# Low parts of weight chunks by an accumulating transfer in block two of a three-block layer stack

## The chip, the core and the metric

The kernel runs on one core of one Trainium2 chip. The metric is the device time of one execution in microseconds (us), the median of several runs; lower is better. A core has five engines that run their own instruction streams and meet at semaphores: TensorE (PE in the profile; its weight loads are PEld), VectorE (DVE), ScalarE (ACT), GpSimd (POOL) and SyncE (SP). Transfers run on 16 DMA engines beside them.

## What is computed

Three transformer-like blocks in a row on 256 tokens of width 2048, all in float32. Block two is the one concerned:

```python
u = jnp.einsum('bsd,dc->bsc', x, w_in[l])
conv_out = conformer_conv_group(u[..., :CONV_CH], u[..., CONV_CH:c0], ...)
gdn_out = gated_deltanet_group(u[..., c0:c1], u[..., c1:c2], u[..., c2:c3], u[..., c3:], ...)
mix = jnp.einsum('bsm,md->bsd', jnp.concatenate([conv_out, gdn_out], axis=-1), w_out[l])
x = layer_norm(alpha * x + mix, ln1_g[l], ln1_b[l])
gu = jnp.einsum('bsd,df->bsf', x, w_gate_up[l])
hid = jax.nn.silu(gu[..., :D_FF]) * gu[..., D_FF:]
ffn = jnp.einsum('bsf,fd->bsd', hid, w_down[l])
x = layer_norm(alpha * x + ffn, ln2_g[l], ln2_b[l])
```

One input projection feeds a depthwise convolution over 31 tokens and a gated delta rule with 8 heads; an output projection joins them; a feed-forward part follows.

## The kernel before

**Two parts for each number.** TensorE multiplies in a rounded form of float32 (`F32R`). To keep the result close to float32, each operand is split: the high part is the value rounded, the low part is the value less its high part. A product is then three matmuls: high by high, high by low, low by high (`products`, L704 to L708).

**Chunks and the ring.** All weights of the three blocks stream through a ring of 4 slots (`RING`). A chunk is 256 rows by 512 columns of a weight matrix, 512 KB, laid out as 128 partitions by 1024 numbers. The plan (`plan_weights`) numbers all 1124 chunks in the order in which they are used; chunk g goes through slot g mod 4 of three buffers: `ring` (as loaded), `w_hi` and `w_lo`. For one chunk:

- SyncE (`load`, L577 to L583) waits until the slot's earlier chunk has its low part (`lo_ready`), then issues the load. It issues the loads one after another, in the plan's order.
- ScalarE (`split`, L1528 to L1542) waits for the load, and for TensorE to have done with the slot's earlier chunk (`w_used`), copies `ring` to `w_hi`, which rounds (L1539), and signals `hi_ready`.
- VectorE (`split`, L2251 to L2264) waits for `hi_ready`, subtracts `w_hi` from `ring` into `w_lo` (the instruction is recorded at L2196, the line of its helper `tt`), and signals `lo_ready`.
- TensorE (`chunk`, L710) waits for `lo_ready` and does the chunk's matmuls. Its first matmul of a chunk signals that the chunk before it is done with (`w_used`).

ScalarE and VectorE make the chunks three ahead of TensorE (`AHEAD`, in `splits`). GpSimd (L690 on) sets up a few tables at the start of the kernel and does nothing after that.

**The order of work in block two.** The stages of the weights are cvg0 and cvg1 (inputs of the convolution, chunks 328 to 359), qkv (6 tiles of 512 columns with 8 chunks each, 360 to 407), z (2 tiles, 408 to 423), wout2 (4 tiles, 424 to 455), then gu and down2. A qkv chunk is 24 matmuls of 256 columns, the chunks of z and wout2 are 12 of 512 columns.

The convolution, the short convolutions, the gates and the delta rule run between the chunks of cvg1, qkv, z and wout2. They are cut into numbered steps by a table written by hand (`Slots`); each of the three engines has a generator `second_mixers` and takes one step after each half of a chunk (`next(side)`). Steps meet each other at semaphores, so a step that is late on one engine can hold another, and the chunks that come after the step in that engine's stream wait with it. On VectorE the taps of the convolution (recorded at L2202, the helper `stt`) are most of these steps.

Of the kernel before, what the change touches and what calls it, by code (L numbers as in the profile page):

```python
# [10 lines left out]
ALU = mybir.AluOpType  # L11
ACT = mybir.ActivationFunctionType
# [9 lines left out]
RING = 4  # L22
# [143 lines left out]
def plan_weights():  # L166

    first = [("aqk", 2), ("av", 2), ("bq", 2), ("bkv", 1), ("cqk", 4), ("cv", 2), ("ag", 2), ("bg", 2),
             ("cg", 2), ("merge", 12), ("wo", 4)]
    second = [("cvg0", 2), ("cvg1", 2), ("qkv", 6), ("z", 2), ("wout2", 4),  # L170
              ("gu", 2 * D_FF2 // TW), ("down2", 4)]
    third = [("qkm", 3), ("qi", 1), ("vm", 2), ("qkc", 2), ("vc", 1), ("qka", 3), ("va", 2), ("om", 2),
             ("wout3", 4), ("up3", D_FF3 // TW), ("down3", 4)]
    order = first + second + third
    tiles, plan, widths, landed, u0 = [0, 0], {}, [], [], 0
    for name, n in order:
        chunks = {"down2": D_FF2 // P // CH, "down3": D_FF3 // P // CH}.get(name, KT // CH)
        plan[name] = Section(n, chunks, len(widths), tiles, u0)
        total = n * (chunks + BW // P // CH) if name == "merge" else n * chunks
        for c in range(total):  # L180
            widths.append(WIDTHS.get(name, TW))
            before = landed[-RING] if len(landed) >= RING else 0
            landed.append(before + 16)
        if name == "merge":
            tiles = [t + n for t in tiles]
        else:
            tiles[u0] += (n + 1) // 2
            tiles[1 - u0] += n // 2
            u0 = (u0 + n) % 2
    return plan, widths, landed  # L190
# [23 lines left out]
def build(nc, I, out):  # L214
    plan, widths, landed = plan_weights()
    ctx = ExitStack()
    with ctx:
        free = [-(-nc.sbuf_base // 32) * 32]

        def sb(name, shape, dt=F32, at=None):  # L220

            if at is None:
                at = free[0]
                free[0] += -(-4 * int(np.prod(shape[1:])) // 32) * 32
            return nc.alloc_sbuf_tensor_at(name, shape, dt, offset=at)

        def sem(name):
            return ctx.enter_context(nc.semaphore(name))
# [4 lines left out]
        ring = sb("ring", [P, RING, CH, TW])  # L233
        w_hi = sb("w_hi", [P, RING, CH, TW], F32R)
        w_lo = sb("w_lo", [P, RING, CH, TW], F32R)
# [50 lines left out]
        def lodges(g, more):  # L286

            return isinstance(more, int) and g + more * RING in lodged

        def weights_of(g, more):  # L290

            return lodged[g + more * RING] if lodges(g, more) else (w_hi[:, g % RING], w_lo[:, g % RING])

        def area(at, *shape, of=arena):
            n = int(np.prod(shape))
            assert at + n <= ARENA, (at, shape)
            v = of[:, at:at + n]
            if len(shape) == 2:
                v = v.rearrange("p (a b) -> p a b", b=shape[1])
            elif len(shape) == 3:  # L300
                v = v.rearrange("p (a b c) -> p a b c", b=shape[1], c=shape[2])
            return v
# [18 lines left out]
        hi_ready = [sem(f"hi_ready{s}") for s in range(RING)]  # L321
        lo_ready = [sem(f"lo_ready{s}") for s in range(RING)]
        w_used = [sem(f"w_used{s}") for s in range(RING)]
        xh_ready, y_hi_ready, y_split = sem("xh_ready"), sem("y_hi_ready"), sem("y_split")
        y_part = sem("y_part")
        h_primed_hi, h_primed = sem("h_primed_hi"), sem("h_primed")
# [58 lines left out]


        y1 = area(0, 24, S)
        sig = ln_gb[:, 0, 0:2 * TW].rearrange("p (t n) -> p t n", t=2)
        m_tok = ln_gb[:, 0, 2 * TW:4 * TW].rearrange("p (t n) -> p t n", t=2)
        m_tok_r = ln_r[:, 2 * TW:4 * TW].rearrange("p (t n) -> p t n", t=2)  # L390
        m_bias = ln_gb[:, 1, 0:3 * TW].rearrange("p (b n) -> p b n", b=3)
        a_qk, a_v = area(6144, 8, S), area(8192, 2, BW)
        a_b, a_e = area(10240, 4, S), area(11264, 2, 4, S)
        a_qe, a_ke = area(13312, 2, 4, S), area(15360, 2, 4, S)
        a_sq, a_rn = area(13312, 8, S), area(15360, 4, S)
# [294 lines left out]
        @block.gpsimd  # L690
        def _(pool):
            n = Count()
            pool.iota(posi.bitcast(I32), [[1, P]], base=0, channel_multiplier=0).then_inc(pool_made, 1)
            pool.iota(posj.bitcast(I32), [[0, P]], base=0, channel_multiplier=1).then_inc(pool_made, 1)

            pool.memset(table[:], 0.0).then_inc(pool_made, 1)
            pool.memset(a_at, 0.0).then_inc(pool_made, 1)
            pool.memset(area(13312, 16, S), 0.0).then_inc(pool_made, 1)

        @block.tensor  # L700
        def _(pe):
# [813 lines left out]
        def _(act):  # L1515
            n = Count()
# [11 lines left out]
            def split(g, more=0, rows=None):  # L1528

                s, width = g % RING, TW  # L1530
                if isinstance(more, int):
                    g, more = g + more * RING, 0
                    if g >= len(widths):
                        return
                    width = widths[g]
                act.wait_ge(w_landed[s], landed[g] + more * 16)
                if g >= RING and not lodges(g, more):
                    act.wait_ge(w_used[s], g // RING + more)
                last = act.activation(weights_of(g, more)[0][:, :, 0:width], ring[:, s, :, 0:width], ACT.Copy)  # L1539
                if rows is not None:  # L1540
                    last = act.activation(h_hi[:, s], hid[:, rows:rows + CH, :], ACT.Copy)
                last.then_inc(hi_ready[s], 1)  # L1542

            def splits(sec, u, it, hidden=False, before=None, side=None, every=1, halves=False, final=False, normed=False):

                for c in range(AHEAD, AHEAD + sec.chunks):
                    if before is not None:
                        before(c - AHEAD)
                    split(sec.chunk(u, c), sec.more(it), c % sec.chunks * CH if hidden and not (final and c >= sec.chunks) else None)
                    if side is not None and (c - AHEAD) % every == every - 1:  # L1550
                        next(side)
                        if halves:
                            next(side)
                if normed:
                    ln_root(0)
# [232 lines left out]
            for g in range(AHEAD):  # L1788
                split(g)
                if g == 0:  # L1790
                    take_x(range(2))
# [38 lines left out]
            for j in range(4):  # L1830
                for b in range(3):
                    g, more = sec.first + b * MERGE + AHEAD, j * (3 * MERGE // RING)
# [259 lines left out]
            for t, u, it in tiles_of(act, sec, True):  # L2092
                splits(sec, u, it, before=None if t else turned_conv(1), side=side, halves=True)
                act.wait_ge(tile_done[u], sec.taken(t)[1])
                if t >= 2:
                    act.wait_ge(conv2_done, 2 * t - 2)
                last = act.activation(c_raw[:, u, :, RP:RP + S], ps[:, 2 * u:2 * u + 2, :].rearrange("p a (c s) -> p (a c) s", c=2),
                                      ACT.Copy)
                if t >= 4:
                    link(last)  # L2100
                    for c in range(4):
                        last = act.activation(c_qkv[:, 4 * t + c], c_raw[:, u, c, 0:S], ACT.Copy, scale=scw[:, 0, 4 * t + c:4 * t + c + 1])
# [84 lines left out]
        def _(dve):  # L2187
            n = Count()
# [6 lines left out]
            def tt(o, a, b, op):  # L2195
                return dve.tensor_tensor(o, a, b, op)  # L2196
# [54 lines left out]
            def split(g, more=0, rows=None):  # L2251

                s, width = g % RING, TW
                if isinstance(more, int):
                    g, more = g + more * RING, 0
                    if g >= len(widths):
                        return
                    width = widths[g]
                dve.wait_ge(hi_ready[s], g // RING + 1 + more)
                hi, lo = (v[:, :, 0:width] for v in weights_of(g, more))  # L2260
                last = tt(lo, ring[:, s, :, 0:width], hi.bitcast(F32), ALU.subtract)
                if rows is not None:
                    last = tt(h_lo[:, s], hid[:, rows:rows + CH, :], h_hi[:, s].bitcast(F32), ALU.subtract)
                last.then_inc(lo_ready[s], 1)  # L2264
# [551 lines left out]
            for g in range(AHEAD):  # L2816
                split(g)
                if g == 0:
                    take_x(range(2))
# [58 lines left out]
            for j in range(4):  # L2878
                for b in range(3):
# [22 lines left out]
                    if b:  # L2902
                        dve.wait_ge(tile_free[branch], sec.tiles[branch] + it + 1)
                        last = tt(m_tok, m_tok, sig, ALU.add)
# [357 lines left out]
```

## Time and profile before

| | us |
|---|---|
| median of 3 runs | 3340.86 |
| the runs | 3338.77 to 3341.61 |
| the profiled execution's own time | 3337.49 |
| its span (first to last instruction) | 3335.6 |
| TensorE busy | 3305.1 |
| VectorE busy | 2153.4 |
| ScalarE busy | 1646.6 |

The mean clock granted to TensorE is 0.998 of full speed. The busy time of an engine is the time in which at least one of its instructions runs. Matmuls are pipelined and their ends are modelled, so their mean durations overlap: 12 matmuls of 0.39 us follow each other in less than 3 us. A row of waits names who was idle, before which line, and whose instruction ended the idle time. Loads are listed with the time from their issue to their landing.

### The profile page before, as it was taken

How to read it: one execution, taken by the hardware profiler on the slowest of the kernel's cores; microseconds unless marked ns; L12 is line 12 of the kernel's file. 1: busy time of each engine (PE TensorE's matmuls, PEld its weight loads, DVE VectorE, ACT ScalarE, POOL GpSimd, SP SyncE). 2: the span in 40 equal slices, each digit the busy share in tenths (PEclk: the TensorE clock that was granted, in tenths of full speed). 3: DMA queues.
4: the chain of work that ended last, by engine and by line, in shares of the span. 5: the costliest groups of instructions: out<-in, count | busy, mean ns of one | idle time of the engine just before them, and what ended most of it. 6: DMA issues, size and time to landing. Idle time of an engine off the chain costs nothing.

```text
span 3335.6 us, 46189 instructions
## 1 busy us (share of the span) xinstructions
PE 3305.1 (99%) x18224; PEld 2793.5 (84%) x18224; DVE 2153.4 (65%) x2807; ACT 1646.6 (49%) x2000; POOL 6.3 (0%) x9
## 2 busy tenths in 40 slices
PE   9999999999999999999999999999999999999998
PEld 7887888888888987888888888898898888888886
DVE  6867655555577997654444577778775644457766
ACT  4445544444445566344444455544554445555554
POOL 0000000000000000000000000000000000000000
PEclk9999999999999999999999999999999999999999
DMA  6554566666655633666656655555446565565554
GB/s 205 155 177 152 158 197 197 198 200 202 217 174 170 182 116 114 211 188 190 190 187 193 207 196 195 181 160 182 158 149 218 164 195 188 182 210 201 193 193 157
DMA packets 324323, 608.86 MB, mean 183 GB/s; under 512 B 28381, under 2 KB 42719, under 8 KB 322872
## 3 DMA queue, kind: packets, MB, share of 16 engines
q1 hardware_dynamic: 318360, 587.62, 55.4%
q10 hardware_dynamic: 5792, 18.88, 1.5%
q8 instruction: 118, 1.93, 0.2%
q14 instruction: 53, 0.43, 0.0%
HBM read 604.32 MB, written 2.10 MB: 182 GB/s over the span
## 4 chain that ended last, share of the span: by engine, by line
PE 95%; DVE 3%; ACT 1%; DMA 1%; issue 0%; SPq 0%; ACTq 0%; DVEq 0%
PE ps L706 27%; PE ps L708 26%; PE ps L707 26%; PE ps L742 7%; PE ps L750 3%; DVE xtok L2202 1%; DVE w_lo L2196 1%; DVE arena L2202 1%; DMA ring<-in_w_in 1%; PE ps L721 0%; PE ps L986 0%; PE ps L957 0%; PE ps L932 0%; PE ps L956 0%; PE ps L969 0%
## 5 line engine op out<-in xcount | busy, mean ns | idle before, releaser
L2196 DVE TENSOR_TENSOR w_lo<-ring,w_hi 128x1024 fp32r<-128x1024 f32 (+2 forms) x1124 | 1354.2, 1209 | 1044.5 <-ACT w_hi L1539 865.5
L1539 ACT ACTIVATE w_hi<-ring 128x1024 fp32r<-128x1024 f32 (+2 forms) x1124 | 1171.6, 1047 | 1416.2 <-PE ps L706 1255.1
L706 PE MATMUL ps<-w_hi,x_both 128*128 128x512 f32 (+1 forms) x2248 | 881.0, 392 | 1.6 <-DVE x_both L2196 1.6
L708 PE MATMUL ps<-w_hi,x_both 128*128 128x512 f32 (+1 forms) x2248 | 866.4, 385 | 0.0
L707 PE MATMUL ps<-w_lo,x_both 128*128 128x512 f32 (+1 forms) x2248 | 865.9, 385 | 0.0
L706 PEld LDWEIGHTS ps<-w_hi,x_both 128*128 128x128 f32 x2248 | 422.3, 188 | 89.7 <-issue 10.9
L708 PEld LDWEIGHTS ps<-w_hi,x_both 128*128 128x128 f32 x2248 | 422.3, 188 | 82.5
L707 PEld LDWEIGHTS ps<-w_lo,x_both 128*128 128x128 f32 x2248 | 422.8, 188 | 76.8
L706 PE MATMUL ps<-w_hi,h_hi 128*128 128x512 f32 x864 | 336.2, 389 | 0.0
L707 PE MATMUL ps<-w_lo,h_hi 128*128 128x512 f32 x864 | 336.1, 389 | 0.0
L708 PE MATMUL ps<-w_hi,h_lo 128*128 128x512 f32 x864 | 336.1, 389 | 0.0
L742 PE MATMUL ps<-x_both,w_hi 128*128 128x512 f32 x1000 | 250.8, 393 | 0.2
L742 PEld LDWEIGHTS ps<-x_both,w_hi 128*128 128x128 f32 x1000 | 179.8, 189 | 32.9 <-DVE x_both L2196 0.5
L706 PEld LDWEIGHTS ps<-w_hi,h_hi 128*128 128x128 f32 x864 | 162.2, 188 | 34.0 <-DVE h_lo L2196 0.3
L708 PEld LDWEIGHTS ps<-w_hi,h_lo 128*128 128x128 f32 x864 | 162.2, 188 | 34.0
L707 PEld LDWEIGHTS ps<-w_lo,h_hi 128*128 128x128 f32 x864 | 162.2, 188 | 33.1
L706 PE MATMUL ps<-w_hi,y_hi 128*128 128x512 f32 x448 | 174.7, 390 | 0.0
L708 PE MATMUL ps<-w_hi,y_lo 128*128 128x512 f32 x448 | 174.4, 389 | 0.0
L707 PE MATMUL ps<-w_lo,y_hi 128*128 128x512 f32 x448 | 174.3, 389 | 0.0
L706 PE MATMUL ps<-x_both,w_hi 128*128 128x256 f32 x584 | 168.0, 288 | 0.0
L708 PE MATMUL ps<-x_both,w_lo 128*128 128x256 f32 x584 | 165.1, 283 | 0.1
L707 PE MATMUL ps<-x_both,w_hi 128*128 128x256 f32 x584 | 165.1, 283 | 0.0
(387 smaller groups left out, 3057.0 us busy)
## 6 DMA issues: line engine op xcount, KB each, us to landing
ring<-in_w_in SPq DMA_DIRECT2D x416, 512.0 KB, 3.6
ring<-in_w_down SPq DMA_DIRECT2D x216, 512.0 KB, 4.6
ring<-in_w_gate_up SPq DMA_DIRECT2D x176, 512.0 KB, 3.4
ring<-in_w_up SPq DMA_DIRECT2D x128, 512.0 KB, 4.2
ring<-in_w_out SPq DMA_DIRECT2D x64, 512.0 KB, 4.7
ring<-in_w_branch SPq DMA_DIRECT2D x36, 512.0 KB, 4.0
ring<-in_w_in SPq DMA_DIRECT2D x48, 384.0 KB, 3.0
ring<-in_w_o SPq DMA_DIRECT2D x32, 512.0 KB, 4.5
```

The source lines that it names most:

```text
L706: first = pe.matmul(out, left[0], right[0], start=start, stop=False)
L707: pe.matmul(out, left[0], right[1], start=False, stop=False)
L708: return first, pe.matmul(out, left[1], right[0], start=False, stop=stop)
L742: first = pe.matmul(ps[:, at + e, :], hi[:, k, e * P:(e + 1) * P], x_both[:, c * CH + k].rearrange("p h s -> p (h s)"), start=(c == 0 and ...
L750: last = pe.matmul(ps[:, at + e, 0:S], lo[:, k, e * P:(e + 1) * P], x_hi[:, c * CH + k, :], start=False, stop=(c == chunks - 1 and k == CH ...
L1539: last = act.activation(weights_of(g, more)[0][:, :, 0:width], ring[:, s, :, 0:width], ACT.Copy)
L2196: return dve.tensor_tensor(o, a, b, op)
L2202: return dve.scalar_tensor_tensor(o, a, s, b, op0, op1, **kw)
```

## The change

For every second chunk of qkv, of z and of the first two tiles of wout2 (40 chunks, numbers 360, 362, ... 438), the low part is made in another way. ScalarE, after rounding the chunk to `w_hi`, makes a second copy with the scale −1 into `w_lo`, and only then signals `hi_ready`. GpSimd waits for that signal, issues a transfer from `ring` to `w_lo` that adds to what `w_lo` holds, waits until it has landed, and signals `lo_ready`. VectorE skips these chunks. All else stays: the other chunks, the order of the loads, the steps between the chunks.

```diff
@@ -291,6 +291,9 @@
             return lodged[g + more * RING] if lodges(g, more) else (w_hi[:, g % RING], w_lo[:, g % RING])
 
+        by_transfer = {g for name, n in (("qkv", 6), ("z", 2), ("wout2", 2))
+                       for g in range(plan[name].first, plan[name].first + n * plan[name].chunks, 2)}
+
@@ -321,6 +324,7 @@
         w_used = [sem(f"w_used{s}") for s in range(RING)]
+        lo_landed = sem("lo_landed")
@@ -696,6 +700,12 @@
             pool.memset(area(13312, 16, S), 0.0).then_inc(pool_made, 1)
+            for i, g in enumerate(sorted(by_transfer)):
+                s = g % RING
+                pool.wait_ge(hi_ready[s], g // RING + 1)
+                pool.dma_start(w_lo[:, s], ring[:, s], accum_op=ALU.add).then_inc(lo_landed, 16)
+                pool.wait_ge(lo_landed, 16 * (i + 1))
+                pool.sem_inc(lo_ready[s], 1)
@@ -1537,6 +1547,8 @@
                 last = act.activation(weights_of(g, more)[0][:, :, 0:width], ring[:, s, :, 0:width], ACT.Copy)
+                if isinstance(more, int) and g in by_transfer:
+                    last = act.activation(w_lo[:, s], ring[:, s], ACT.Copy, scale=-1.0)
@@ -2256,6 +2268,8 @@
                     width = widths[g]
+                    if g in by_transfer:
+                        return
```

The first of the 40 is rounded as TensorE reaches the end of cvg1, the last as it is in wout2's second tile.

## Rows read from the trace of the kernel before

**Rows 1.** The page: span, busy us (share of the span) and instructions of each engine.

```profile
span 3335.6 us, 46189 instructions
PE 3305.1 (99%) x18224; PEld 2793.5 (84%) x18224; DVE 2153.4 (65%) x2807; ACT 1646.6 (49%) x2000; POOL 6.3 (0%) x9
```

**Rows 2.** The page: the chain that ended last, its shares by engine.

```profile
PE 95%; DVE 3%; ACT 1%; DMA 1%; issue 0%; SPq 0%; ACTq 0%; DVEq 0%
```

**Rows 3.** Stretches of 50 us in block two: busy time by engine.

```profile
core 0: us, PE busy (x) PEld busy (x) DVE busy (x) ACT busy (x) POOL busy (x), PEclk, DMA share, GB/s
1087.00:1137.00 50.00, 50.00 (x423) 48.91 (x422) 49.79 (x96) 26.20 (x30) 0.00 (x0) 1.00 0.63 186
1137.00:1187.00 50.00, 49.68 (x408) 48.31 (x406) 49.32 (x94) 29.50 (x37) 0.00 (x0) 1.00 0.51 148
1187.00:1237.00 50.00, 47.32 (x896) 44.13 (x896) 46.90 (x93) 31.98 (x50) 0.00 (x0) 1.00 0.43 124
1237.00:1287.00 50.00, 45.37 (x814) 35.24 (x801) 45.71 (x93) 26.51 (x48) 0.00 (x0) 1.00 0.38 109
```

**Rows 4.** Waits from 1060 to 1420 us: who waited for whom, us, times, longest.

```profile
engine line waited for: us in total, times, longest us
ACT w_hi L1539 <- PE ps L706: 99.1, 62, 3.2
...
PE ps L1265 <- ACT arena L1983: 1.9, 1, 1.9
...
PE ps L1366 <- DVE arena L3077: 1.1, 1, 1.1
```

**Rows 5.** Stretches of block two, ScalarE's roundings (L1539) alone: us, busy (count).

```profile
core 0: us, ACT busy (x), PEclk, DMA share, GB/s
...
1068.00:1160.00 92.00, 32.26 (x32) 1.00 0.62 183
1160.00:1238.00 78.00, 18.85 (x18) 1.00 0.42 124
1238.00:1318.00 80.00, 16.77 (x16) 1.00 0.34 105
1318.00:1362.00 44.00, 16.81 (x16) 1.00 0.68 237
```

**Rows 6.** Timeline of ScalarE in qkv: start, us, what ran, [idle before, releaser].

```profile
1096.74 1.06 ACT L1539 ACTIVATE w_hi<-ring 128x1024 fp32r<-128x1024 f32 x1 [1.09 <-PE ps L706]
1099.62 1.06 ACT L1539 ACTIVATE w_hi<-ring 128x1024 fp32r<-128x1024 f32 x1 [1.82 <-PE ps L706]
1102.50 1.06 ACT L1539 ACTIVATE w_hi<-ring 128x1024 fp32r<-128x1024 f32 x1 [1.82 <-PE ps L706]
```

**Rows 7.** Groups from 1070 to 1330 us: count, busy us, mean ns, idle before.

```profile
L2196 DVE TENSOR_TENSOR w_lo<-ring,w_hi 128x1024 fp32r<-128x1024 f32 x68 | 83.0, 1223 | 8.7 <-ACT w_hi L1539 8.1 <-DVE arena L2196 0.2
...
L1539 ACT ACTIVATE w_hi<-ring 128x1024 fp32r<-128x1024 f32 x68 | 71.4, 1055 | 61.6 <-PE ps L706 61.6
```

**Rows 8.** A stretch of 10 us: busy time by engine (columns as in rows 3).

```profile
1180.00:1190.00 10.00, 8.12 (x71) 7.51 (x71) 8.44 (x16) 9.57 (x16) 0.00 (x0) 1.00 0.40 118
```

**Rows 9.** Waits of SyncE's queue over the whole kernel.

```profile
SPq L583 <- DVE w_lo L2196: 2257.3, 899, 9.8
```

**Rows 10.** Landing times: of ring loads from 1080 to 1430 us, and median of 1 MB loads.

```profile
DMA to landing us min/median/max: 3.3/3.8/10.9
...
ln_gb<-in_ln_g ACTq DMA_DIRECT2D x5, 1024.0 KB, 7.2
ln_gb<-in_ln_b ACTq DMA_DIRECT2D x5, 1024.0 KB, 10.0
```

**Rows 11.** Transfers from 1062 to 1330 us: queue (packets, MB, share), loads (median landing).

```profile
q1 hardware_dynamic: 19060, 36.74, 46.1%
...
ring<-in_w_in SPq DMA_DIRECT2D x62, 512.0 KB, 3.7
```

## The prediction, made before the changed kernel was run

> **What bounds the kernel now.** I read the busy times first, then the chain that ended last, then stretches of block two. TensorE is busy 3305.1 of 3335.6 us [rows 1], and 95% of the chain is TensorE's [rows 2]: whatever lightens another engine can return only time in which TensorE stands idle. In the part that the change touches, VectorE is nearly full: 49.79 of 50 us, 49.32, 46.90 and 45.71 in four stretches in a row [rows 3]. The same rows show what that costs TensorE: it is busy 50.00, 49.68, 47.32 and 45.37 us, so idle 0.32 + 2.68 + 4.63 = 7.63 us from 1137 to 1287. That is the whole prize for block two's middle. The waits say that it isn't all VectorE's: TensorE's longest there, 1.9 us, ended with ScalarE, and the next, 1.1 us, with VectorE [rows 4].
>
> How much room do the weights have? ScalarE rounds one chunk per chunk of TensorE, so its roundings count chunks [rows 5]: 32 in 92 us from 1068 to 1160 (2.88 us each, and in the timeline they start 2.88 us apart [rows 6]), 18 in 78 us (4.33), 16 in 80 us (5.0), 16 in 44 us (2.75). The rounding of a chunk begins as TensorE begins the chunk three ahead of it, which the timeline shows as 1.82 us of waiting for TensorE and then 1.06 us of work. So a low part has three chunk times to get ready (8.6 us at 2.88), and its ring slot has four (11.5 us) for load, rounding and low part together.
>
> **The change, part by part.** The 40 transferred chunks are numbers 360 to 438, every second one: 24 of the qkv stage, 8 of z, 8 of the first half of wout2. As weights are made three chunks ahead, about 32 chunk times fall into the fast early stretch, 18 and 16 into the slow middle ones, and 12 into wout2 at 2.75.
>
> Removed: 40 subtractions of 1.223 us on VectorE [rows 7], 49 us. From 1068 to about 1160 that gives nothing: TensorE has no idle time there to give back, so VectorE's free time turns into waiting for ScalarE. In the middle some 17 of them (21 us) go from a VectorE that sets the pace, and the return is between nothing and the 7.63 us of idle time. I take 4: about half, since the 1.9 us wait belongs to ScalarE, and the steps of the mixer still wait on each other across engines.
>
> Added on ScalarE: 40 negated copies at the length of the rounding, 1.055 us [rows 7], 42 us. They lie in its 1.82 us of waiting per chunk [rows 6], and it has 99.1 us of such waiting in the region [rows 4]. Only from 1180 to 1190, where it is busy 9.57 of 10 us [rows 8], is that cover gone; one or two copies there cost TensorE up to 2 us, which is in the halving above. But the copies move the signal: high part and negative are both done 2.1 us after the start, not 1.06.
>
> Added on GpSimd: 40 times wait, issue, wait for landing, signal. GpSimd does 9 instructions, 6.3 us, in the whole kernel [rows 1], set-up work at its start, so nothing is queued behind these waits but the next transfer. That is the point: **one transfer at a time, one per two chunks.** If issue to signal takes Y, four chunks can't go faster than 2Y. Who waits for it: TensorE, for the low part, and SyncE, which issues the ring's loads in order and waits for the low part of the slot's chunk before each [rows 9]; a late slot also holds the load behind it.
>
> Y has no row in this trace. Lower end: the fastest load of 512 KB, 3.3 us from issue to landing. Upper end: the slowest, 10.9 us [rows 10]. What lies nearest: the transfer reads ring slot and negated copy, 1 MB in all, and the kernel's 1 MB loads, also issued beside the ring's loads, land after 7.2 and 10.0 us (median) [rows 10]. The other way round: q1's 19060 packets took 46.1% of 16 engines in 268 us, or 0.104 us each [rows 11]; a 512 KB load is 256 rows of 2 KB, 16 per engine, 1.66 us of its median 3.7 [rows 11], so 2.04 us are fixed. Two reads' worth plus one load's share in between gives 2.04 + 3.32 + 1.66 = 7.0. I take Y = 7.2.
>
> The sum. Early: four chunks take 14.4 instead of 11.5 us, 2.9 more, 8 times: +23.2. Middle: 14.4 against 17.3 and 20.0, no cost, and 2.1 + 7.2 = 9.3 us fits three chunk times of 13 and 15. wout2: 14.4 against 11.0, 3 times: +10.2. The slot's own turn, load 3.7 + ScalarE 2.1 + 7.2 = 13.0 us, is shorter than 14.4 and adds nothing. The lead of the weights doesn't pay for it either: 9.3 us is already more than the 8.6 they have early. Total 23.2 + 10.2 − 4 = +29 us. On the profiled execution (3337.49 us, of which 3335.6 is span) that is 3366.9; the median of the runs, 3340.86, stands 3.4 us above that execution, so I forecast **3370 us**.
>
> The data path also takes load: each transfer adds 3.3 us of the 16 engines per two chunks (5.8 us early), beside two loads' 3.3 us. That is above one, by rows of loads from HBM; it points the same way as Y = 7.2, and I don't count it twice.
>
> **The rivals.** *It fits.* With Y up to about 5.5 us (2Y = 11.0, the shortest four chunks), nothing waits. For it: plain loads of half these bytes land after 3.7 us [rows 11], and this transfer doesn't leave the core's memory. Against it: the 1 MB rows. The Trainium skill, page "DMA: Bandwidth & Descriptors", section "Anatomy of one DMA — SWDGE (gpsimd) path", puts a transfer issued by GpSimd at 2.0 us plus its bytes at 436 GB/s, so 3.2 us for 512 KB and an estimated 4.4 with both reads; by that rule this rival holds and the time is 3337 us. The trace speaks against the rule here: 3.7 us where it gives 3.2, and 7.2 to 10.0 where it gives 4.4. What this rival is worth: 4 us, 3337 us, and no change that could be seen, since a measurement of this kernel tells about 0.2%, 6.7 us, from nothing. That holds up to Y = 6.2, where the stalls (0.9 × 8 + 1.4 × 3 = 11.4) less 4 reach 7 us. Chance 0.20.
>
> *Faster.* The same, and VectorE alone had held TensorE from 1137 to 1287: all of the 7.63 us come back, 3333 us, just over the bound. It needs Y under 5.5 and ScalarE's wait of 1.9 us gone too, though ScalarE gets more work exactly there. Decided by whether TensorE is still idle between 1187 and 1287. Chance 0.08.
>
> *Much slower.* The transfer is held up by more than bytes: Y = 10.9, the slowest load [rows 10]. Four chunks then take 21.8 us: +10.3 × 8 early, +4.5 × 4.5 and +1.8 × 4 in the middle, +10.8 × 3 in wout2, 142 − 4 = +138, 3479 us; at 10.0 it is 3444. Even the middle stalls. For it: three passes over the data (two reads and a write) and an addition, none of which the trace prices. VectorE runs two-operand instructions of 1.2 us back to back meanwhile, and an issue that had to sit out one of those would be at Y = 8.4, 5.3 × 8 + 5.8 × 3 − 4 = +56 us, 3397. The Trainium skill, page "SBUF — State Buffer", section "Who interferes with whom", states that GpSimd's writing of descriptors is locked out by some VectorE copies, but not by instructions with two operands, which take only the read side; no run here shows either. Chance of Y over 8.5: 0.25.
>
> **How the numbers follow.** My forecast is Y between 6.2 and 8.5, +7 to +58 us, its own range 3347 to 3399: chance 0.47. With the much slower case, slower by over 0.2% gets 0.72; the same 0.20; faster 0.08. The range that holds 8 in 10 must reach into "it fits" and up to the slowest load: 3334 to 3480.
>
> **What would show it.** Right: from 1068 on, TensorE idle some 1.5 us every second chunk in qkv, ended by the transfer or by GpSimd; ScalarE waiting for loads, not only for TensorE; four chunks 14 us apart in qkv and wout2, unchanged from 1160 to 1318; the transfer's landing time near 7 us; VectorE's share in 1087 to 1187 well under full. Wrong: TensorE gapless in qkv and a landing time under 5.5 us, or stalls in z as well, which mean a Y above 10. If the landing is near 7 us and the total still doesn't move, my claim that transfers run one at a time is at fault; if the stalls come while the transfers leave GpSimd idle between them, the ring's loads are what is late.

## The result and the profile after

The changed kernel takes 3424.57 us (median of 4 runs, 3421.03 to 3427.24) against 3340.47: a ratio of 1.0255, with a 95% interval from 1.0243 to 1.0267. It is slower by 84 us. The prediction had the direction, the place and the mechanism, but with 3370 us little more than a third of the loss.

The page of the changed kernel: span, busy times, the chain that ended last by engine, and GpSimd's transfers with their median landing time.

```profile
span 3423.2 us, 46267 instructions
PE 3335.0 (97%) x18224; PEld 2815.8 (82%) x18224; DVE 2109.3 (62%) x2767; ACT 1684.4 (49%) x2040; POOL 40.9 (1%) x49
...
PE 88%; DMA 7%; DVE 2%; ACT 1%; issue 1%; SPq 0%; POOLq 0%; ACTq 0%; DVEq 0%
...
w_lo<-ring POOLq DMA_DIRECT2D x40, 512.0 KB, 8.4
```

The chain was 95% TensorE and 1% transfers [rows 2]; now it is 88% and 7%, some 240 us of transfers. VectorE is relieved as meant, 2109 us for 2153 [rows 1].

Where the time went is read from the first and last start of matmuls that only one stage has: those of 256 columns are qkv's, those with `y_lo` wout2's. The matmul line of before, then of after:

```profile
L708 PE MATMUL ps<-x_both,w_lo x384: 274/283/287, 1070.0 to 1238.5; 128*128 128x256 f32 x192
...
L708 PE MATMUL ps<-w_hi,y_lo x128: 389/389/397, 1318.4 to 1405.5; 128*128 128x512 f32 x128
```

```profile
L718 PE MATMUL ps<-x_both,w_lo x384: 278/283/416, 1071.6 to 1299.0; 128*128 128x256 f32 x192
...
L718 PE MATMUL ps<-w_hi,y_lo x128: 388/389/632, 1378.1 to 1492.6; 128*128 128x512 f32 x128
```

qkv lasts 227.4 us instead of 168.5, +58.9. z, from the end of the one to the start of the other, lasts 79.1 instead of 79.9. wout2 lasts 114.5 instead of 87.1, +27.4. With 1.6 us at the entry these make the span's 87.

Stretches of 50 us of the changed kernel (columns as in rows 3):

```profile
1087.00:1137.00 50.00, 37.90 (x282) 36.17 (x282) 23.21 (x50) 22.90 (x25) 5.17 (x6) 0.93 0.73 168
1137.00:1187.00 50.00, 38.73 (x268) 37.23 (x268) 27.17 (x58) 19.96 (x23) 4.31 (x5) 0.86 0.74 174
...
1287.00:1337.00 50.00, 46.79 (x1044) 37.09 (x1045) 46.38 (x105) 32.10 (x62) 4.29 (x5) 1.00 0.66 165
...
1387.00:1437.00 50.00, 37.51 (x135) 28.82 (x134) 11.00 (x10) 18.86 (x20) 5.17 (x6) 0.86 0.79 208
```

Where TensorE was full and VectorE too [rows 3], both now stand idle, 12 and 27 of 50 us from 1087 to 1137. The chain from 1087 to 1137 us (start, us, what) says what they wait for:

```profile
1090.24 8.79 DMA w_lo<-ring
1099.03 0.03 issue
1099.05 0.02 POOLq L708
1099.07 0.52 issue
1099.59 8.32 DMA w_lo<-ring
```

Nothing but transfers, end to end: 8.4 us or so of one, 0.56 us from its landing to the next issue, again. From 1081.29 to 1126.69 us five turns take 45.4 us, 9.08 each, for two chunks that took 5.76. Two rows of the waits of the whole kernel say whom TensorE and ScalarE wait for (L708 is the signal that GpSimd gives after a landing):

```profile
PE ps L716 <- POOLq L708: 56.2, 26, 4.8
...
ACT w_hi L1549 <- DMA ring<-in_w_in: 68.4, 25, 4.1
```

The landing times of the transfers issued from 1070 to 1180 us, and of those from 1290 to 1345 us:

```profile
L706 POOL DMA_DIRECT2D w_lo<-ring x12: 862/862/865, 1071.7 to 1173.2; - x12
...
DMA to landing us min/median/max: 8.3/8.6/9.0
...
DMA to landing us min/median/max: 4.5/4.9/5.7
```

The same transfer takes 8.6 us in qkv and 4.9 in z. VectorE can't be the reason: it is busy 46.38 of 50 us where the transfer is quick and 11.00 from 1387 to 1437, where it again takes 8.3 (median). What differs is what starts with it. In both stages SyncE stands at the slot that the transfer holds; its waits from 1090 to 1137 us, then from 1300 to 1337:

```profile
SPq L587 <- POOLq L708: 39.2, 5, 8.1
...
SPq L587 <- POOLq L708: 32.2, 4, 8.3
```

In qkv the signal that ends one transfer frees, at the same instant, GpSimd for the next and SyncE for two loads: GpSimd issues at 1090.24, SyncE's loads start at 1090.22 and 1090.82. In z GpSimd still has to wait for ScalarE: the transfer that lands at 1302.17 frees the loads, and the next one is issued only at 1307.87. All 40 transfers divide in this way. The 29 that start within 1.0 us of two loads land after 7.7 to 10.0 us, the two that start so close to one load after 6.6 and 6.7, the nine with none after 4.5 to 6.9. That reading is theory A below.

### The profile page after: what moved, and what is told of

It reads as the page before. It is cut to its first block, busy times and chain, and to the rows that moved or that the text cites. A ratio compares the mean times of both kernels' runs of the same rounds, so it can differ in the third digit from the quotient of the medians.

```text
span 3423.2 us, 46267 instructions
## 1 busy us (share of the span) xinstructions
PE 3335.0 (97%) x18224; PEld 2815.8 (82%) x18224; DVE 2109.3 (62%) x2767; ACT 1684.4 (49%) x2040; POOL 40.9 (1%) x49
## 4 chain that ended last, share of the span: by engine, by line
PE 88%; DMA 7%; DVE 2%; ACT 1%; issue 1%; SPq 0%; POOLq 0%; ACTq 0%; DVEq 0%
PE ps L716 25%; PE ps L718 24%; PE ps L717 24%; PE ps L752 7%; DMA w_lo<-ring 7%; PE ps L760 3%; DVE xtok L2214 1%; DMA ring<-in_w_in 1%; PE ps L731 0%; PE ps L996 0%; DVE w_lo L2208 0%; ACT w_hi L1549 0%; PE ps L967 0%; PE ps L942 0%; PE ps L966 0%
## 5 line engine op out<-in xcount | busy, mean ns | idle before, releaser
L2208 DVE TENSOR_TENSOR w_lo<-ring,w_hi 128x1024 fp32r<-128x1024 f32 (+2 forms) x1084 | 1305.4, 1208 | 1134.6 <-ACT w_hi L1549 956.4
L716 PE MATMUL ps<-x_both,w_hi 128*128 128x256 f32 x584 | 177.8, 304 | 39.3 <-POOLq L708 39.3
L718 PE MATMUL ps<-x_both,w_lo 128*128 128x256 f32 x584 | 172.3, 295 | 0.3 <-issue 0.3
L717 PE MATMUL ps<-x_both,w_hi 128*128 128x256 f32 x584 | 172.4, 295 | 0.0
```

What stands on the lines that cost most here:

```text
L716: first = pe.matmul(out, left[0], right[0], start=start, stop=False)
L717: pe.matmul(out, left[0], right[1], start=False, stop=False)
L718: return first, pe.matmul(out, left[1], right[0], start=False, stop=stop)
```

## The experiments

**Half the bytes in the ring's loads.**

```diff
-sp.dma_start(ring[:, g % RING, :, at:...], src.rearrange(row, p=P))
+ks = 1 if halved else CH        # halved in qkv, z and wout2
+sp.dma_start(ring[:, g % RING, 0:ks, at:...], src[0:ks * P].rearrange(row, p=P))
```

> The changed kernel, but the ring's loads of qkv, z and wout2 bring only the first of the chunk's two row blocks (256 KB); the second keeps what was there, so the products with it are left out of what is computed. Theory A (a transfer takes 8.4 us in qkv because the signal that releases it also releases two ring loads, which share the 16 engines with it): two loads' engine time falls from 3.3 to 1.7 us, the landing from 8.4 to about 6.7 us, four chunks from 18.2 to 14.5 us, the time to about 3374 us. Theory B (the accumulating transfer itself is slow, whatever runs beside it): the landing stays at 8.4 us and the time at 3415 us or more.

Measured: 3373.17 us, ratio to the kernel before 1.0103 (1.0087 to 1.0118). Landing times of the transfers issued from 1070 to 1180 us:

```profile
L708 POOL DMA_DIRECT2D w_lo<-ring x16: 859/862/865, 1070.3 to 1177.0; - x16
...
DMA to landing us min/median/max: 5.9/6.3/7.7
```

The transfer didn't change, only what runs beside it, and its landing falls from 8.6 to 6.3 us. 15 turns from 1070.27 to 1176.97 us make 14.2 us for four chunks. Theory A's numbers, nearly to the microsecond; B is out as the whole cause.

**A plain copy in place of the accumulation.**

```diff
-pool.dma_start(w_lo[:, s], ring[:, s], accum_op=ALU.add).then_inc(lo_landed, 16)
+pool.dma_start(w_lo[:, s], ring[:, s]).then_inc(lo_landed, 16)
```

> The changed kernel, but the transfer copies the ring slot over the negated part and adds nothing, so the subtraction of the high part is left out of 40 low parts. Theory A (engines shared with two loads): only the second read falls away, about 1.3 of its 2.65 us of engine time; landing about 7 us, time about 3385 us. Theory B (reading, adding and writing back is what is slow): landing 5.6 us or less, what the ring's loads take at the same time; time about 3345 us.

Measured: 3374.81 us, 1.0108 (1.0093 to 1.0124). Landing from 1070 to 1180 us, then from 1290 to 1345:

```profile
L706 POOL DMA_DIRECT2D w_lo<-ring x15: 527/527/595, 1070.7 to 1173.8; - x15
...
DMA to landing us min/median/max: 6.3/6.7/7.3
...
DMA to landing us min/median/max: 2.9/3.1/6.7
```

Accumulating costs 1.8 to 1.9 us in both places (8.6 less 6.7, 4.9 less 3.1), and the place costs 3.6 to 3.7 in both kinds. The landing is nearer to A's 7 than to B's 5.6, the time lower than A's 3385. The turn here isn't GpSimd's any more: it waits for ScalarE before 33 of 40 transfers, and four chunks take 14.7 us, about a slot's own turn (load 5.6, ScalarE 2.1, transfer 6.7).

**The transfer kept apart from the loads that its signal frees.**

```diff
                 pool.sem_inc(lo_ready[s], 1)
+                for k in (g + RING, g + RING + 1):
+                    pool.wait_ge(w_landed[k % RING], landed[k])
```

> The changed kernel, but after a transfer GpSimd also waits until the two ring loads that its signal released have landed, before it issues the next one: the same bytes, kept apart in time. If the 8.4 us are a collision with the two loads, a transfer lands after 4.5 to 5 us and the loads after about 4; the turn gets longer all the same (5 + 0.6 + 5 = 10.5 us for two chunks) and the time rises to about 3455 us. If the transfer itself takes that long in qkv, it still lands after 8 us and the time is above 3520 us.

Measured: 3481.89 us, 1.0428 (1.0409 to 1.0447). Landing from 1070 to 1180 us:

```profile
L706 POOL DMA_DIRECT2D w_lo<-ring x10: 859/859/862, 1077.2 to 1173.2; - x10
...
DMA to landing us min/median/max: 4.5/4.5/4.5
```

The same transfers in the same stage with the same bytes to load, and each lands after 4.5 us, without spread. So 4.1 of the 8.6 us are the collision. Which of the things that a transfer and a load share makes them wait, no run separates. Keeping them apart only makes the turn longer: nine turns from 1077.24 to 1173.17 us, 10.66 each for two chunks (expected: 10.5); the time rose 27 us further than the expected 3455.

**Two transfers in flight.**

```diff
-pool.dma_start(w_lo[:, s], ring[:, s], accum_op=ALU.add).then_inc(lo_landed, 16)
-pool.wait_ge(lo_landed, 16 * (i + 1))
+pool.dma_start(w_lo[:, s], ring[:, s], accum_op=ALU.add).then_inc(lo_landed[s], 16)
 pool.sem_inc(lo_ready[s], 1)
...
+pe.wait_ge(lo_landed[g % RING], landings(g + more * RING))
```

SyncE gets the same wait before it reloads such a slot. Two smaller edits go with it: two semaphores of block three become one, which makes room for the new ones, and SyncE's loop over the loads of qkv is unrolled. No run has these by themselves.

> The changed kernel, but GpSimd issues a transfer as soon as its chunk is rounded, without waiting for the one before; TensorE and SyncE wait for the landing themselves (one semaphore for each of the two slots). If one transfer at a time sets the pace of qkv (four chunks in two turns of 9.1 us, 18.2 us), the slot's own turn binds next (load 5.6, ScalarE 2.1, transfer 8.4, little between: 16.4 us) and the time falls by some 28 us to about 3396 us. If the engines' time is what is short, the transfers get longer as they overlap (over 9.5 us) and the time stays between 3415 and 3425 us.

Measured: 3383.07 us, 1.0133 (1.0118 to 1.0149): 41 us come back, more than the expected 28. Landing from 1070 to 1180 us:

```profile
L714 POOL DMA_DIRECT2D w_lo<-ring x15: 859/859/865, 1070.0 to 1172.1; - x15
...
DMA to landing us min/median/max: 4.5/5.5/8.6
```

Waiting for one transfer at a time was what set the pace. The median transfer also lands sooner, after 5.5 us, but the collision isn't gone: from 1080 to 1120 us the transfers come in threes, which land after 4.5, 8.4 and 5.5 us, then 4.5, 8.6 and 5.4. The slow one of each three is issued about 1 us after two loads (at 1086.03, the loads at 1084.73 and 1085.14), and TensorE waits 3.8 and 2.7 us for these two. 14 turns from 1069.96 to 1172.10 us make 14.6 us for four chunks, still 3 above the 11.5 of before. What sets these 14.6 isn't settled: the medians of the slot's turn (load 5.2, ScalarE 2.1, transfer 5.5) make only 12.8, with a slow transfer of 8.4 it is 15.7.

**Every fourth chunk.**

```diff
-for g in range(plan[name].first, plan[name].first + n * plan[name].chunks, 2)}
+for g in range(plan[name].first, plan[name].first + n * plan[name].chunks, 4)}
```

> Every fourth chunk by transfer instead of every second (20 transfers). If one transfer at a time on GpSimd's queue is the only bound, four chunks (11.5 us) hold one transfer of 9.1 us and nothing stalls: 3337 us. If the slot's own turn binds as well (load 4 to 5.6, ScalarE 2.1, transfer 7 to 8.4, 0.6 between), four chunks of that slot take 14 to 16.7 us and the time is between 3362 and 3395 us.

Measured: 3350.97 us, 1.0037 (1.0024 to 1.005). Between the two theories and equal to neither. In qkv the transfers land after 5.0 us (median) and come, from 1079 to 1149 us, 11.3 to 12.1 us apart, about the 11.5 of four chunks; TensorE is busy 49.52 of 50 us from 1087 to 1137. The slot's turn binds only just, because the landing is shorter than I had put it. Most of the loss lies after 1287, where TensorE is busy 46.78 and 45.23 us in two stretches that were full before: it waits 3.2 us at 1334.99 and 4.8 at 1352.58, each time until just after a transfer of wout2 has landed (1334.89 and 1352.44). The second of these takes 10.2 us, beside the two 1 MB loads of the normalisation.

**VectorE's relief alone.**

```diff
-pool.dma_start(w_lo[:, s], ring[:, s], accum_op=ALU.add).then_inc(lo_landed, 16)
-pool.wait_ge(lo_landed, 16 * (i + 1))
 pool.sem_inc(lo_ready[s], 1)
...
-if isinstance(more, int) and g in by_transfer:
-    last = act.activation(w_lo[:, s], ring[:, s], ACT.Copy, scale=-1.0)
```

> VectorE skips the 40 subtractions and nothing replaces them: no second copy, no transfer, GpSimd only passes the signal on. The low parts of these 40 chunks are left out (old values stand there). The most that the relief of VectorE can give. If VectorE held TensorE in block two's middle: 3331 to 3334 us (all 7.6 us of idle time and nothing lost). The prediction's gain term: 3336.5 us. If the mixer's steps wait for each other rather than for VectorE: 3339 us or no change.

Measured: 3332.36 us, 0.9981 (0.9972 to 0.999), 6.6 us faster than the 3338.95 beside it. From 1237 to 1287 us:

```profile
1237.00:1287.00 50.00, 49.53 (x893) 39.68 (x892) 40.55 (x87) 27.46 (x49) 0.00 (x0) 1.00 0.36 108
```

TensorE has 4.2 us more than before [rows 3], where VectorE was the pace; the spans of the two traced executions differ by 3.8 us (3331.8 and 3335.6). ScalarE's 1.9 us wait stays. In this order of work it is about the most that relieving VectorE of these 40 can give, since nothing takes their place.

**ScalarE's copies alone.**

```diff
-            for i, g in enumerate(sorted(by_transfer)):
-                ...
-                    if g in by_transfer:
-                        return
```

> ScalarE makes the 40 negated copies, and VectorE then makes the low parts as before; no transfer. The cost of the second copy by itself. The prediction had it hidden but for up to 2 us: 3338 to 3341 us. If the trace of the middle-only run is right that the copies delay the mixer's steps where ScalarE is full (1180 to 1240): 3341 to 3345 us.

Measured: 3343.32 us, 1.0013 (1.0004 to 1.0022), 4.4 us slower. TensorE's longest waits from 1060 to 1420 us:

```profile
PE ps L1269 <- ACT arena L1989: 2.6, 1, 2.6
PE ps L1359 <- ACT arena L1999: 2.0, 1, 2.0
```

And a stretch of 50 us of the same kernel (columns as in rows 3):

```profile
1187.00:1237.00 50.00, 44.86 (x782) 41.73 (x784) 45.32 (x88) 36.85 (x56) 0.00 (x0) 1.00 0.41 117
```

The wait of 1.9 us [rows 4] has grown to 2.6, a new one of 2.0 has come, and TensorE has 2.5 us less from 1187 to 1237 than before [rows 3]. One thing differs from the changed kernel: here VectorE's subtraction waits for the second copy too. How much of the 4.4 us is that isn't known; the two waits above are ended by ScalarE.

**The middle, and the late part of it.** Two kernels with transfers only where two chunks take 8.7 us and more.

```diff
+        by_transfer = set(range(plan["qkv"].first + 34, plan["z"].first + 16, 2))   # 394 to 422
+        by_transfer = set(range(plan["qkv"].first + 46, plan["z"].first + 16, 2))   # 406 to 422
```

> Transfers only for every second chunk from 394 to 422, where two chunks take 8.7 to 10 us (15 transfers). The gain term of the prediction: VectorE gets 18 us back where it is the pace, TensorE 4 of its 7.6 us of idle time: 3336.5 us. If VectorE alone held TensorE there: 3333 us. If a transfer of 9.1 us from signal to signal still stalls the late part of qkv, or ScalarE's second copy delays the mixer: 3341 to 3346 us.

> Transfers only for every second chunk from 406 to 422 (9 transfers, mostly the z stage), after the stretch in which ScalarE is full. If VectorE's relief there gives TensorE the 3.1 us that the middle-only run won from 1237 to 1287, and ScalarE's copies cost nothing so late: 3335 to 3336 us. If not: 3338 to 3340 us, no change.

Measured: 3339.9 us, 1.0006 (0.9996 to 1.0015), and 3339.52 us, 1.0001 (0.9992 to 1.001). Neither can be told from no change. The middle-only kernel:

```profile
1187.00:1237.00 50.00, 44.24 (x750) 41.42 (x751) 38.12 (x78) 35.49 (x53) 4.30 (x5) 0.97 0.69 174
1237.00:1287.00 50.00, 48.48 (x938) 38.37 (x937) 42.71 (x95) 32.91 (x58) 4.31 (x5) 1.00 0.63 150
```

TensorE wins 3.1 us in the second stretch and loses 3.1 in the first [rows 3], where ScalarE is fuller. The transfers land after 4.6 us (median) and hold nobody. The late kernel was to avoid the loss; its first stretch is no better (43.80 of 50 us), though it has only two transfers there, and its second has 47.87. Two of TensorE's waits in the late kernel:

```profile
PE ps L1342 <- issue: 2.5, 2, 2.0
...
PE ps L1369 <- ACT arena L2004: 1.0, 1, 1.0
```

Most of the loss comes as ScalarE makes its first two negated copies, at 1219.76 and 1228.65: TensorE waits 1.0 us for ScalarE at 1226.21 and 2.0 us at 1231.44, and the kernel before has neither wait there. The middle-only kernel has both too (1.0 at 1225.41, 2.1 at 1230.70). What ends the longer one the profile doesn't name.

**The subtraction on GpSimd.** With relief worth 6.6 us and the copies costing 4.4, a way without copies could beat both kernels.

```diff
-pool.dma_start(w_lo[:, s], ring[:, s], accum_op=ALU.add).then_inc(lo_landed, 16)
-pool.wait_ge(lo_landed, 16 * (i + 1))
-pool.sem_inc(lo_ready[s], 1)
+pool.tensor_tensor(w_lo[:, s], ring[:, s], w_hi[:, s].bitcast(F32), ALU.subtract).then_inc(lo_ready[s], 1)
```

The second copy on ScalarE is gone too; the middle version uses chunks 394 to 422.

> The same 40 low parts made by a subtraction on GpSimd: no second copy, no transfer. It should get VectorE's relief (6.4 us in the relief-only run) without ScalarE's copies (4.4 us in the copy-only run). How long GpSimd takes for 128 by 1024 isn't known from any run here. If under about 5.7 us and beside VectorE at no cost to it: 3332 to 3335 us, faster than both kernels. If GpSimd takes more than two chunk times, qkv stalls as with the transfers: over 3350 us. If the two engines slow each other down, the relief is given back: 3338 us or more.

> As the run before, for every second chunk from 394 to 422 only (15 subtractions on GpSimd), where two chunks take 8.7 to 10 us and TensorE has idle time. If GpSimd takes less than 8 us and doesn't slow VectorE: 3332 to 3335 us. If they slow each other: 3338 us or more.

Measured: 3368.21 us, 1.0088 (1.0074 to 1.0102), and 3345.82 us, 1.0021 (1.0012 to 1.003). Both slower. Groups from 1070 to 1330 us of the kernel with all 40:

```profile
L706 POOL TENSOR_TENSOR w_lo<-ring,w_hi 128x1024 fp32r<-128x1024 f32 x30 | 77.6, 2586 | 175.9 <-ACT w_hi L1547 175.9
...
L2210 DVE SCALAR_TENSOR_TENSOR arena<-ln_gb,colp,arena 128x256 f32<-128x256 f32 x120 | 66.8, 617 | 0.2
```

GpSimd is quick enough, 2.59 us of 5.76. But the same 120 steps of VectorE take 617 ns on average; in the kernel before they took 477 (50.2 us in all). The average mixes two kinds, as the least, median and longest duration show, before and here:

```profile
L2202 DVE SCALAR_TENSOR_TENSOR arena<-ln_gb,colp,arena x120: 442/480/485, 1140.1 to 1276.8; 128x256 f32<-128x256 f32 x120
...
L2210 DVE SCALAR_TENSOR_TENSOR arena<-ln_gb,colp,arena x120: 442/477/2644, 1157.7 to 1303.5; 128x256 f32<-128x256 f32 x120
```

The 105 steps with no subtraction of GpSimd beside them are as fast as ever (442 to 486 ns). The 15 that run beside one take up to 2644 ns, about as long as the subtraction itself. Over the three groups of such steps VectorE pays 50.8 us in this stretch, for subtractions of its own that are 45.1 us less.

## Why the prediction was right or wrong

**Right: who binds, and where.** "One transfer at a time, one per two chunks" is what the chain shows, and lifting it returned 41 us. Early qkv and wout2 lost, z didn't (79.1 for 79.9 us). The gap on TensorE is ended by GpSimd's signal, VectorE's share fell, ScalarE waits for loads, all as written. It also held that the sum takes max(2Y, four chunks) and adds nothing for the slot's turn or the lead. For the slot's turn that was luck. The loads took 5.6 us, not 3.7, so the slot's turn was 16.3 us (5.6 + 2.1 + 8.6) and not 13.0; it stayed under 18.2 only because Y was long too. In the kernel with the plain copy, whose transfer takes 6.7 us, about the Y of the prediction, four chunks take 14.7 us, and GpSimd is no longer what sets them.

**Wrong: the size of Y, 7.2.** The turn is 9.08 us: on average 8.5 from issue to landing, and 0.56 from landing to the next issue. Put into the prediction's own sum, 9.08 gives (18.2 − 11.5) × 8 + (18.2 − 17.3) × 4.5 + (18.2 − 11.0) × 3 = 79 us, less the gain. Over all 21 turns from 1071.71 to 1265.99 us the mean is 9.25, which gives 84, less the gain; measured were 84. So it is one term that failed, in two places.

First, "two reads' worth plus one load's share in between". The part without a load was overestimated: 2.04 + 3.32 = 5.4, where the transfer kept apart takes 4.5. The share of the loads was underestimated: not one load at 1.66 us but two, freed by the same signal, cost 4.1. The prediction had both pieces in hand. It wrote that SyncE waits for the low part and that "a late slot also holds the load behind it", and didn't ask when these held loads start: with the next transfer, in every turn of qkv up to 1265.99 us.

Second, the step from landing to the next issue (wait, signal, issue) was counted as nothing.

The row chosen as nearest, the 1 MB load at 7.2 us, was near by accident: it too is issued beside other loads, and no run has one alone. Here a rule deserves its due. By the Trainium skill, page "DMA: Bandwidth & Descriptors", section "Anatomy of one DMA — SWDGE (gpsimd) path", the transfer takes an estimated 4.4 us if both reads count as bytes. The trace agrees: alone it takes 4.5. The prediction turned that estimate down because loads with company, issued by SyncE and ScalarE, were slower; that spoke about the company.

**The middle and wout2.** The late part of qkv was to cost nothing at 8.66 us for two chunks; at 9.08 it costs a little. wout2 lost 27.4 us against 10.2. The turn explains 7.2 × 3 = 21.6; there the turns are also longer (six from 1378.02 to 1433.87 us, 9.3 each), and the two 1 MB loads of the normalisation run beside them, landing after 7.2 and 9.5 us. At 9.3 us the turns make 22.8 of the 27.4 us; the rest isn't accounted for.

**The gain, 4 us.** Its parts were both off. The relief is worth 6.6 us by itself, most of the 7.63 us of idle time; the copies cost up to 4.4, where the prediction gave them up to 2. Net about 2, and in the two kernels that had only the part with idle time nothing to be measured.

**The rivals.** "It fits" would need Y up to 5.5 us. The transfer alone has that with its 4.5 us. But with every second chunk transferred no kernel here gets it in qkv for nothing: kept apart, two chunks take 10.66 us; with two in flight the median is 5.5 us, and four chunks still take 14.6. "Faster" was priced at 3333 us, and the relief alone reaches 3332.36, with ScalarE's wait of 1.9 us still there; with the copies and transfers little or nothing of it is left. The much slower case priced Y = 8.4 at 3397 us; that Y came true, by a cause that this rival didn't name, and the 0.56 us and wout2 make the rest. That GpSimd's issue might have to sit out VectorE's instructions isn't borne out: the issue takes 0.86 us in every stage (the very first 1.01), whether VectorE is full or not.

**TensorE's clock** was left out. In the changed kernel the granted clock is 0.93 and 0.86 of full speed in the stretches with gaps, where it was 1.00; from 1100.83 to 1104.03 us, for one, matmuls of 256 columns start 0.21 us apart, the lower of the two levels, and 0.12 before and after. As long as the transfer sets the turn, slower matmuls should only shorten the gap that follows; no run separates the two.

## What to carry to other kernels

When a transfer is put into a ring, ask what its completion releases: if one signal frees the next transfer and the loads that queued behind it, they collide in every turn, as in qkv here, and the transfer's price is the one with them beside it. Price a new operation alone first, then add the company that it will have at the moment when it starts. And before moving work off a full engine, measure the relief alone: here it was worth 6.6 us of 3339, so nothing that costs more could pay.

## What the runs showed of the hardware that was not expected

- An accumulating transfer of 512 KB within the core's memory lands after 4.5 us when kept apart from loads, 10 times out of 10, and after 7.7 to 10.0 when it starts with two loads of 512 KB; a plain copy of the same size takes 2.9 at the least. Accumulating adds 1.6 to 1.9 us, and 0.33 us to GpSimd's issue (0.86 for 0.53).
- A subtraction of 128 by 1024 float32 numbers takes GpSimd 2.35 us at the least and 2.59 on average beside VectorE, whose steps with two operands take up to 2.64 us meanwhile instead of 0.48 (15 of 120 in one group; the other 105 are not slower). The Trainium skill, page "SBUF — State Buffer", section "Who interferes with whom", has this: an instruction of VectorE with two operands in SBUF contends with a GpSimd instruction that reads SBUF. The trace agrees.
